# Unread products of constants beside the attention steps, and one output bank fewer in the context's attention

### What does this kernel compute?

```python
# x: 512 queries over 512 + 256 keys; ctx: 256 queries over 256 keys (layer 0 only)
s = concat([q @ k.T for k, _ in kvs]) * scale
p = softmax(s)
o = p @ v                                        # plain heads, windowed heads
w = p[:, :, 0] - lam * p[:, :, 1]                # differential heads
o = rms_norm(w @ v, g_sub) * (1.0 - lam_init)
...
x = x + gate * (concat([oa, ob, oc]) @ w_out)    # then the feed-forward network
```

### What does the change do?

A product of the identity with constants goes behind the value products and `ada` in two places: of 512 columns in program steps 38 to 41 of each large attention, and of 256 columns in program steps 2 to 21 of the context's attention. Nothing reads the result. It is written to bank 7, so the context's outputs all go to bank 6, as the large attention's do, and the first value product of a group of heads there waits until the group before it has been scaled, not the one before that. ScalarE's early split of output weights keeps its old condition under another name (`wide`).

```diff
-            att = dict(one_out=S[:2] == ("att", "x"), ada_bank={}, S=S, ...)
+            att = dict(one_out=S[0] == "att", ada_bank={}, S=S, ...)
...
-            def keep_busy(n, bank):
+            def keep_busy(n, bank, w=4 * P):
                 for _ in range(n):
-                    pe.matmul(PS[:, bank, :], IDENT, PACK[:, 0:4 * P], start=True, stop=True)
+                    pe.matmul(PS[:, bank, 0:w], IDENT, PACK[:, 0:w], start=True, stop=True)
...
                     ada(S, i, ada_rows)
+                    if S[:2] == ("att", "x") and ADA_LAST + 1 < i < len(steps) + 2:
+                        keep_busy(1, 7)
+                    if S[:2] == ("att", "c") and 2 <= i < len(steps) + 2:
+                        keep_busy(1, 7, 2 * P)
...
-                    if att["one_out"] and len(steps) - 4 <= i < len(steps) - 4 + AHEAD:
+                    if att["wide"] and len(steps) - 4 <= i < len(steps) - 4 + AHEAD:
                         split(IDS["out", S[1], S[2]][i - len(steps) + 4])
```

More of the change, by code:

```diff
@@ L668, in finish_plan @@
         def finish_plan(S, steps, turns, groups, PTt, nt):
-            att = dict(one_out=S[:2] == ("att", "x"), ada_bank={}, S=S, steps=steps, turns=turns, groups=groups, PT=PTt, nt=nt)
+            att = dict(one_out=S[0] == "att", ada_bank={}, S=S, steps=steps, turns=turns, groups=groups, PT=PTt, nt=nt)
             att["wide"] = any(st["nk"] > 512 for st in steps)
```

### What did one profiled run look like?

How to read it: one execution, slowest core, us unless ns; L and a number is a source line. 1 busy time by engine, 2 the same in 40 slices (tenths; PEclk the granted TensorE clock), 3 DMA queues, 4 the chain that set the end, 5 groups by cost and what they waited for, 6 DMA issues and landing times.

```text
span 3680.4 us, 49853 instructions
## 1 busy us (share of the span) xinstructions
PE 3539.6 (96%) x19676; PEld 2805.2 (76%) x19676; DVE 1760.3 (48%) x2938; ACT 1521.6 (41%) x2558; POOL 1461.8 (40%) x986
## 2 busy tenths in 40 slices
PE   7999898999999999999999989999999989999998
PEld 5766576888799776578888768878887768878886
DVE  5766634433344766633552687162114677262114
ACT  4445544433355436434332345443223345443222
POOL 4520023444488520024444444444444443434442
PEclk8999988999999999999999999999999999999999
DMA  7613512333366420523333213323333212313331
GB/s 229 161 46 115 172 46 69 93 100 94 95 182 176 122 54 25 171 74 101 97 91 103 72 43 86 98 63 98 98 92 88 70 47 76 109 54 102 98 94 61
DMA packets 642465, 355.58 MB, mean 97 GB/s; under 512 B 70469, under 2 KB 614841, under 8 KB 642233
## 3 DMA queue, kind: packets, MB, share of 16 engines
q1 hardware_dynamic: 630379, 339.66, 32.1%
q10 hardware_dynamic: 11854, 12.72, 1.1%
HBM read 346.28 MB, written 6.05 MB: 96 GB/s over the span
## 4 chain that ended last, share of the span: by engine, by line
PE 87%; DVE 6%; ACT 3%; issue 2%; DMA 1%; POOL 1%; SPq 0%; ACTq 0%; DVEq 0%
PE psum L846 67%; PE psum L1043 5%; PE psum L1076 3%; PE psum L1094 2%; PE psum L870 2%; DVE neg_max L1908 1%; ACT work L1495 1%; POOL w_lo L829 1%; PE psum L1123 1%; PE psum L942 1%; PE psum L998 1%; PE psum L1101 1%; PE psum L977 1%; DMA w_ada_first<-in_w_ada_dram 1%; PE psum L1288 1%
## 5 line engine op out<-in xcount | busy, mean ns | idle before, releaser
L829 POOL TENSOR_TENSOR w_lo<-w_raw,w_hi 128x256 fp32r<-128x256 f32 (+3 forms) x936 | 1399.9, 1516 | 2149.5 <-ACT w_hi L1346 2149.1
L846 PE MATMUL psum<-h_hi,w_hi 128*128 128x512 f32 (+1 forms) x2864 | 1080.5, 377 | 2.3 <-POOL w_lo L829 1.3
L846 PE MATMUL psum<-h_lo,w_hi 128*128 128x512 f32 (+1 forms) x2864 | 1056.5, 369 | 0.0
L846 PE MATMUL psum<-h_hi,w_lo 128*128 128x512 f32 (+1 forms) x2864 | 1056.3, 369 | 0.0
L1346 ACT ACTIVATE w_hi<-w_raw 128x1024 fp32r<-128x1024 f32 (+1 forms) x546 | 570.9, 1047 | 656.9 <-PE psum L846 615.8
L846 PEld LDWEIGHTS psum<-h_hi,w_hi 128*128 128x128 f32 x2864 | 542.5, 189 | 114.7 <-issue 20.2
L846 PEld LDWEIGHTS psum<-h_lo,w_hi 128*128 128x128 f32 x2864 | 542.6, 189 | 96.6 <-issue 9.5
L846 PEld LDWEIGHTS psum<-h_hi,w_lo 128*128 128x128 f32 x2864 | 542.2, 189 | 89.6
L846 PE MATMUL psum<-hid_hi,w_hi 128*128 128x512 f32 (+1 forms) x1040 | 393.6, 378 | 1.6 <-POOL w_lo L829 1.6
L846 PE MATMUL psum<-hid_lo,w_hi 128*128 128x512 f32 (+1 forms) x1040 | 392.3, 377 | 0.0
L846 PE MATMUL psum<-hid_hi,w_lo 128*128 128x512 f32 (+1 forms) x1040 | 392.2, 377 | 0.0
(11 more groups left out here) (221 smaller groups left out, 4040.6 us busy)
## 6 DMA issues: line engine op xcount, KB each, us to landing
w_raw<-in_w_up_dram SPq DMA_DIRECT2D x132, 512.0 KB, 3.8
w_raw<-in_w_ff_dram SPq DMA_DIRECT2D x128, 512.0 KB, 4.0
w_raw<-in_w_in_dram SPq DMA_DIRECT2D x92, 512.0 KB, 3.8
w_raw<-in_w_ada_dram SPq DMA_DIRECT2D x80, 512.0 KB, 4.2
w_raw<-in_w_down_dram SPq DMA_DIRECT2D x48, 512.0 KB, 4.1
w_raw<-in_w_mkv_dram SPq DMA_DIRECT2D x32, 512.0 KB, 3.9
w_raw<-in_w_down_dram SPq DMA_DIRECT2D x24, 384.0 KB, 3.5
w_ada_first<-in_w_ada_dram SPq DMA_DIRECT2D x4, 2048.0 KB, 18.2
```

What stands on the lines that cost most here:

```text
L829: m = nc.gpsimd.tensor_tensor(WL[:, c % NSPLIT, k:k + step, :], RAW[:, c % NRAW, k:k + step, :], WH[:, c % NSPLIT, k:k + step, :].bitcast( ...
L846: m = pe.matmul(out_ap, lhs(a, k), rhs(b, k), start=(k == 0 and n == 0), stop=(k == nk - 1 and n == 2))
```

### How long did it take before?

| | |
|---|---|
| profiled execution | 3682.21 us (span 3680.4 us) |
| TensorE busy | 3539.6 us (96%) |
| VectorE, ScalarE, GpSimd busy | 1760.3, 1521.6, 1461.8 us |
| mean granted TensorE clock | 0.976 |
| share of TensorE in the chain that ended last | 87% |
| TensorE's wait for mixing, 558 to 588 us | 5.1 us in 6 waits |

### What happened to the run time?

Change in run time: +0.16%.

The changed kernel takes 3684.1 us (median of 20 executions, 3673.49 to 3689.93) against 3677.3 us before (20 executions of its own): ratio 1.0016, 95% interval 1.0009 to 1.0022, so slower by 3.3 to 8.1 us. The profiled execution does not show this in its length: its span is 3677.9 us, 2.5 us shorter than that of the profile before.

The account below looks back on a forecast made before the run. TensorE alternates short products with waits for VectorE and ScalarE, its clock at half there. If it holds, 8 + 2 x 4 - 5, about 11 us faster; if not, some 8 us slower; hence 3673 us, range 3660 to 3687.

Parts of the forecast that it names:

- the middle that I named: Whole kernel: between about 11 us faster if the clock holds everywhere and some 8 us slower if not, a few microseconds faster.
- Price: Context's attention: ten of twenty half-width products fall where TensorE has no gaps, 0.5 us each, about 5 us on the path.
- Return: Context's last 33 us: full clock shrinks TensorE's work by some 11 us; with waits for VectorE's mixing, perhaps 8 us back.
- Half a chance that the clock holds, else about 8 us slower: Everywhere products were added: half a chance the clock really holds, about 11 us faster; if not, some 8 us slower.
- The bank costs little: Context's attention: losing a bank costs little, since scores and transposes between groups' products leave VectorE time to scale; no size given.
- The large attentions: Both layers: full clock brings some 3 us per layer, plus 1 us at the output product's start; added products mostly hidden.

### Why was the prediction wrong?

**The main cause.** The products among the context's first steps stand on a path where TensorE never waits, so each pushes everything behind it by 0.6 us. With these twelve alone the kernel took 3684.32 us, ratio 1.0020 (1.0010 to 1.0029), like the whole change with 1.0016; their stretch grew from 33.53 to 40.79 us, in the changed kernel to 40.67. I forecast a few microseconds faster, 3673 us within 3660 to 3687; the 3684.1 us measured lie inside the range, but above the 3677.3 us before and not below. The forecast was also not the middle that I named: halfway between 11 us faster and 8 us slower lies 1.5 us faster, and 3673 us is 3.7 us below the 3676.7 us known then.

**Price, mis-sized.** I put ten products into the part without gaps and 0.5 us on each, 5 us. There are twelve, steps 2 to 13, since from step 2 on TensorE first waits behind the scores of step 14; and each costs 0.60 us on average (7.14 / 12). The 0.5 us came from the busy time of existing products, halved with the width. The spacing of starts at full clock, 0.62 us (540.30 to 540.92), is close to the price, and it does not halve with the columns: a full-width one takes 0.96 us (464.27 to 465.23). The Trainium skill, in "FP8 and Floating Point Precision", section "TensorE Precision Notes", has a true 32-bit product make four passes through the array; an estimate from that is 256 x 4 columns at 2.4 GHz, 0.43 us. The trace shows more, 0.62 us.

**Return, the step that failed.** I expected the clock to give back about 8 us in the context's last part if it held. In the changed kernel it rose from 0.54 to 0.64 there, and the part took 30.93 us against 30.67. Two reasons show.

First, the eight products in that part were not hidden. Put there alone they added 7.53 us of TensorE's work, took away only 3.27 us of waiting, and the part grew by 4.26 us at a clock of 0.53, 4.00 of them from the first four products. These stand behind the transposes and value products and ahead of the next scores, and VectorE's next mixing waits for those scores: in the kernel before its maxima waited 0.62 us for the scores of step 16 and the mixing began 1.17 us behind the start of the maxima. From these scores to the transposes that need the mixing it is 3.03 us before and 3.04 us with the products: a product ahead of the scores delays the chain that makes the wait instead of using the wait.

Second, the clock did not hold through: in the changed kernel it fell after two of the four turns. What the higher clock gave, the eight products took back. With the twelve early products alone the last part took 28.94 us, 1.73 us less than before; with the eight added, in the changed kernel, 30.93. In the first turn full clock without products was worth 1.4 us (6.08 to 4.66 us), and the products took back 0.6 us of it (5.26 us in the changed kernel). Had that held for all four turns it would still not have paid for the 7.14 us of the first part.

**Half a chance that the clock holds, else about 8 us slower.** The measured 6.8 us between the medians is near the second figure, but partly by luck: I had 5 us of price in the first part and it was 7.1, which falls due at any clock; the clock held in part; and the output products gave back nearly 4 us. That a product of 0.5 us does not fill a wait of 1.5 us was right.

**The bank costs little: right.** With the bank given up and no product added the kernel took 3676.57 us, ratio 1.000 (0.9992 to 1.0009), and the context's attention 64.11 us against 64.20.

**The large attentions: their steps gained nothing, their output products did.** I booked 3 us per layer for the attention itself, and said beside it that a step takes 4.6 us whether its scores take 1.56 or 2.93 us, because VectorE and ScalarE set the pace. That reading was wrong: the 4.6 us were those of a step whose scores ran at full clock. These are the scores of the last three steps in the second large attention (start, duration), first in the kernel before, then with the context's bank given up alone, which leaves this attention as it was:

```profile
1553.00 2.93 PE L1043 MATMUL psum<-qk_t 32*128 32x512 f32 x8
...
1558.95 2.93 PE L1043 MATMUL psum<-qk_t 32*128 32x512 f32 x8 [0.26 <-ACT work L1495]
...
1565.38 2.93 PE L1043 MATMUL psum<-qk_t 32*128 32x512 f32 x8 [0.64 <-ACT work L1495]
```

```profile
1553.59 1.56 PE L1043 MATMUL psum<-qk_t 32*128 32x512 f32 x8
...
1558.17 1.56 PE L1043 MATMUL psum<-qk_t 32*128 32x512 f32 x8 [1.56 <-ACT work L1495]
...
1562.77 2.93 PE L1043 MATMUL psum<-qk_t 32*128 32x512 f32 x8 [0.65 <-ACT work L1495]
```

At half clock the two steps took 5.95 and 6.43 us, at full clock 4.58 and 4.60: a full clock is worth 3.2 us there, but the products did not bring it. In the changed kernel the first of the four in each layer ran at half clock, for 1.91 us, and its step took 7.31 us in the first layer and 7.32 us in the second. The clock rose behind it, and from the next scores to the output product the time fell from 17.36 to 15.63 us and from 17.56 to 15.69. The two cancel: the attention's end takes 26.0 and 26.1 us with the products, 25.1 and 27.1 us in the profile before. The start of the output product at full clock brought 1.8 us in the first layer (46.55 to 44.73 us) where I had 1. With the products of the large attentions alone the kernel's ratio was 0.9994 (0.9986 to 1.0003), not told from no change.

**The sum.** From the traces: +7.4 us in the context's attention, -1.8 us at the first layer's output product and -2.0 us at the second's (45.62 to 43.65 us from its start to the unread products that already stood ahead of the next stage), and the two ends of the large attentions at +0.96 and -0.98; near +3.6 us, at the low end of the timed 3.3 to 8.1 us. The ratios of the first twelve alone, the last eight alone and the large attentions' alone add up to +0.0022, against +0.0016 (0.0009 to 0.0022) for the whole. The remaining difference is not told apart from scatter between executions.

**Open.** Why the clock fell later when the twelve early products were in can't be said from single traces. Both kernels have the wait of 1.52 us in the first turn; the kernel before had also waited 0.62 us ahead of that turn's first transposes, a wait that is gone with the early products. Whether that decides it was not tested. A product placed behind the scores, inside the wait, was not tried.

### What carries over to other kernels?

Unread products for the clock are worth a try only where the trace shows TensorE waiting in every step; next to a stretch with a granted clock of 1.00 and no gaps they are work like any other. In front of what starts the other engines they lengthen the chain that makes the wait; running while those engines work on what TensorE has already given them may do better, but no run here shows it. And price the return by the same step seen at both clocks, 6.4 against 4.6 us in the large attention, rather than by one step at one clock; count against it that a product which has to raise a fallen clock itself begins at half clock (1.91 us here, against 1.0 to 1.1 at full clock).

### Not expected of the hardware

The second large attention shows how much the clock differs between executions in unchanged work. These are windows over nearly the same steps, ahead of the added products, first in the kernel before, then in the changed one (length; busy us and instructions of TensorE, its weight loads, VectorE, ScalarE and GpSimd; granted clock, DMA share, GB/s):

```profile
1500.00:1556.00 56.00, 50.27 (x366) 28.82 (x368) 35.65 (x60) 28.67 (x58) 4.48 (x2) 0.91 0.56 179
```

```profile
1506.00:1556.00 50.00, 44.97 (x360) 25.75 (x362) 35.49 (x59) 27.79 (x57) 2.42 (x2) 1.00 0.60 192
```

From the first scores of that attention to the value products of step 37 the profile before took 205.6 us (1350.3 to 1555.86), the changed kernel's 199.9 us (1356.7 to 1556.55). The change leaves this code as it was, and the granted clock is what differs in the windows: 5.7 us, about as much as the whole effect. In the four other traces the same stretch took 202.4 to 204.0 us, so the two profiles happen to be the extremes. That is how the profiled span could be shorter after a change that slows the kernel. And in the context's last part the clock fell to half though TensorE never waited longer than 1.53 us in any of these traces.
